# Router logits in single-pass matmuls from hi and lo parts, in a two-layer encoder

### What does this kernel compute?

```python
x = x + mix @ w_out[i]
h = rms_norm(x, ffn_norm[i])
# in ec_moe: 16 experts, each takes its top rows
aff = jax.nn.softmax((hf @ w_router).astype(jnp.float32), axis=-1)
vals, idx = lax.top_k(aff.T, cap)
```

### What does the change do?

The router's weights and the transposed rows are each kept as a hi part (rounded to float32r by ScalarE) and a lo part (the rest, by VectorE), and the product is made by `split_matmul`. The weights are split once at the start of the stage, ahead of the first tile's work on both engines.

```diff
+        r_hi, r_lo = sb("r_hi", [P, KD, E], F32R), sb("r_lo", [P, KD, E], F32R)
...
-        ht = sb("ht", [P, KD, P])
+        ht_hi, ht_lo = sb("ht_hi", [P, KD, P], F32R), sb("ht_lo", [P, KD, P], F32R)
...
             def _(act):
...
-                        act.activation(ht[:], ps_h[:], ACT.Copy).then_inc(ht_done, 1)
+                        act.activation(ht_hi[:], ps_h[:], ACT.Copy).then_inc(ht_done, 1)
+                act.wait_ge(router_loaded, 16)
+                act.activation(r_hi[:], router[:], ACT.Copy).then_inc(r_hi_done, 1)
                 paired(act, TILES, 3, step)
...
             def _(dve):
                 nc.vector.engine_nop().then_inc(logits_done, 1)
+                dve.wait_ge(r_hi_done, 1)
+                dve.tensor_tensor(r_lo[:], router[:], r_hi[:].bitcast(F32), ALU.subtract).then_inc(r_lo_done, 1)
                 dve.wait_ge(subln_loaded, 16)
...
                         dve.scalar_tensor_tensor(h[:, b, :], x[:, b, :], st[:, 20 + b:21 + b], gain_h[:], ALU.mult, ALU.mult).then_inc(h_done, 1)
+                    if on(3):
+                        dve.wait_ge(ht_done, i - 2)
+                        if on(4):
+                            dve.wait_ge(routed, i - 3)
+                        dve.tensor_tensor(ht_lo[:], ps_h[:], ht_hi[:].bitcast(F32), ALU.subtract).then_inc(ht_lo_done, 1)
                     if on(4):
                         dve.wait_ge(routed, i - 3)
...
-                            pe.wait_ge(router_loaded, 16)
-                        pe.wait_ge(ht_done, i - 3)
+                            pe.wait_ge(r_lo_done, 1)
+                        pe.wait_ge(ht_lo_done, i - 3)
                         pe.wait_ge(logits_done, i - 3)
                         for k in range(KD):
-                            mm = pe.matmul(ps_r[:, 0:E], ht[:, k, :], router[:, k, :], start=k == 0, stop=k == KD - 1)
+                            mm = split_matmul(pe, ps_r[:, 0:E], (ht_hi[:, k, :], ht_lo[:, k, :]), (r_hi[:, k, :], r_lo[:, k, :]), k == 0, k == KD - 1)
                         mm.then_inc(routed, 1)
                     if on(3):
                         pe.wait_ge(h_done, i - 2)
                         if on(4):
-                            pe.wait_ge(ht_done, i - 3)
+                            pe.wait_ge(ht_lo_done, i - 3)
```

More of the change, by code:

```diff
@@ L933, in stage_mix @@
         sub_chain, h_chain = sem_("sub_chain"), sem_("h_chain")
+        r_hi_done, r_lo_done, ht_lo_done = sem_("r_hi_done"), sem_("r_lo_done"), sem_("ht_lo_done")
         with nc.Block() as block:
```

### Where does the old version spend its time?

How to read it: one execution, slowest core, us unless ns; L and a number is a source line. 1 busy time by engine, 2 the same in 40 slices (tenths; PEclk the granted TensorE clock), 3 DMA queues, 4 the chain that set the end, 5 groups by cost and what they waited for, 6 DMA issues and landing times. The chain is left out here.

```text
span 4234.5 us, 61256 instructions
## 1 busy us (share of the span) xinstructions
PE 3829.2 (90%) x23524; PEld 3426.0 (81%) x23524; DVE 1417.4 (33%) x2528; ACT 1111.2 (26%) x2110; POOL 181.2 (4%) x274
## 2 busy tenths in 40 slices
PE   5995989896999999997969959898969999999978
PEld 4884868783999999997758848687849999999967
DVE  4555943445100000001355559434351001000013
ACT  3224844322100000001432248443221000000013
POOL 0000000000011110110000000000000011110000
PEclk9997967797999999998989979777979999999989
DMA  5213110132887777784342131102238788777743
GB/s 178 64 61 97 41 49 12 57 111 85 271 246 242 241 233 240 245 250 152 114 139 65 59 97 41 51 13 74 103 107 265 244 245 247 242 236 236 244 141 109
DMA packets 541503, 629.72 MB, mean 149 GB/s; under 512 B 26096, under 2 KB 496240, under 8 KB 541296
## 3 DMA queue, kind: packets, MB, share of 16 engines
q1 hardware_dynamic: 529088, 586.09, 43.7%
q0 software_dynamic: 12288, 41.95, 4.4%
HBM read 551.96 MB, written 81.26 MB: 150 GB/s over the span
## 5 line engine op out<-in xcount | busy, mean ns | idle before, releaser
L1436 PE MATMUL e_ps_w<-e_xt,e_w 128*128 128x160 f32 x8192 | 1127.8, 300 | 1.2 <-ACT e_xt L1328 1.2
L1436 PEld LDWEIGHTS e_ps_w<-e_xt,e_w 128*128 128x128 f32 x8192 | 1119.2, 191 | 2.2 <-issue 1.4
L1436 PE MATMUL e_ps_w<-e_hid,e_w 128*128 128x160 f32 x4096 | 580.2, 300 | 0.0
L1436 PEld LDWEIGHTS e_ps_w<-e_hid,e_w 128*128 128x128 f32 x4096 | 560.8, 190 | 2.0
L1380 DVE TENSOR_TENSOR e_hid<-e_ps_w,e_gate 128x320 f32<-128x320 f32 x128 | 62.9, 491 | 932.3 <-PE e_ps_w L1436 932.3
L87 PE MATMUL p_ps_mm<-p_w_hi,p_ht_hi 128*128 128x512 f32 (+1 forms) x800 | 308.5, 386 | 32.6 <-DVE p_w_lo L287 19.7
L1367 DVE TENSOR_SCALAR e_yp<-e_ps_y,vals 128x256 f32<-128x256 f32 x128 | 61.8, 483 | 735.9 <-PE e_ps_y L1412 735.9
L89 PE MATMUL p_ps_mm<-p_w_hi,p_ht_lo 128*128 128x512 f32 (+1 forms) x800 | 300.0, 375 | 0.0
L88 PE MATMUL p_ps_mm<-p_w_lo,p_ht_hi 128*128 128x512 f32 (+1 forms) x800 | 299.3, 374 | 0.0
L1344 ACT ACTIVATE e_gate<-e_ps_w 128x320 f32<-128x320 f32 x128 | 55.9, 437 | 926.9 <-PE e_ps_w L1436 926.9
L1351 ACT ACTIVATE e_yt<-e_ps_w 128x320 f32<-128x320 f32 x128 | 55.9, 437 | 661.9 <-PE e_ps_w L1436 661.9
(11 more groups left out here) (190 smaller groups left out, 5245.0 us busy)
## 6 DMA issues: line engine op xcount, KB each, us to landing
e_w<-in_w_gate_e SPq DMA_DIRECT2D x128, 1024.0 KB, 5.2
e_w<-in_w_up_e SPq DMA_DIRECT2D x128, 1024.0 KB, 5.7
e_w<-in_w_down_e SPq DMA_DIRECT2D x128, 1024.0 KB, 5.3
p_w_raw<-in_w_in SPq DMA_DIRECT2D x18, 1024.0 KB, 5.4
qkT<-p_qk_st SPq DMA_DIRECT2D x60, 256.0 KB, 2.3
p_x<-y SPq DMA_DIRECT2D x20, 512.0 KB, 3.7
m_x<-y SPq DMA_DIRECT2D x20, 512.0 KB, 4.1
y<-m_x SPq DMA_DIRECT2D x20, 512.0 KB, 2.6
```

The source lines that it names most:

```text
L1436: mm = pe.matmul(ps_w[:, s % 4, m * SLOTS:(m + 1) * SLOTS], w[:, s % RING, k, m * P:(m + 1) * P], (xt if s < 8 else hid)[:, k, :], start=k ...
```

### How fast was the old version?

| | |
|---|---|
| median of 3 runs | 4251.25 us (4249.6 to 4270.22) |
| profiled execution, its own time | 4236.22 us |
| its span | 4234.5 us |
| TensorE busy | 3829.2 us (90%) |
| VectorE busy | 1417.4 us (33%) |
| ScalarE busy | 1111.2 us (26%) |
| granted TensorE clock, mean | 0.921 |
| router product, records | 320 over both layers |
| mixing stage of the first layer | about 804 to 970 us of the span |
| period of one tile in it | 14.4 us (900.10 to 914.50) |
| VectorE idle per tile, up to the second residual add | 4.75 us |

### Faster or slower?

New time over old: 1.0123, so slower.

The changed kernel took 4310.11 us (median of 4 runs, 4302.31 to 4322.23) against 4258.02 us (4 runs of the kernel before, 4249.6 to 4270.22): a ratio of 1.0123, 95% interval 1.0083 to 1.0162. It is slower, by 52 us. The profiled execution has a span of 4320.6 us, against 4234.5 us before.

What follows compares the result with a forecast made beforehand. The prediction took TensorE to bound the mixing stage's steady part, with loads pacing the router product; 14 us of loads, 8 at the start and 10 at the end add 32 us to 4251, giving 4283 us, range 4266 to 4299.

Steps and rivals of the forecast that it cites:

- The loads: Router product in the mixing stage's steady part: 24 loads cost 0.9 us more for each of 8 tiles per layer, 14 us.
- The rival: Router product: short single-pass matmuls at half the spacing, 24 in 1.4 us, giving 4256 us; chance within 0.5% 0.17.
- The start: Mixing stage's start: ScalarE waits for and splits the router's weights before squaring the first tile, 4 us later per layer.
- The clock in the steady part: Steady part of the mixing stage: 24 loads priced at about 2.7 us, with no term for a clock change.
- The drain: Mixing stage's end: last two products each wait 1.2 us for a subtraction, loads add 1 and 1.8 us; 5 us per layer.

### Why was the prediction wrong?

The forecast was 4283 us (4266 to 4299), slower by 32 us; measured were 4310 us, slower by 52 us. The direction was right and the size was not.

**Main cause of the outcome.** The mixing stage is bound by TensorE, and the change puts more into it: eight more weight loads for each tile, longer ends, and a fall of TensorE's clock behind most router bursts. A burst is a tile's 24 router products in a row, 2.8 us. The mixing stages of the two layers together take 55.4 us more in the traces. Of that about 14.5 us are the added loads in the first eight bursts of each layer, 19.6 us the clock falls of the steady part, 7.1 us the start, and 14.2 us the rest of the drain (from the last tile's residual add on, with the last two bursts).

**The loads (forecast 14 us): right.** The step said that eight more loads at 0.11 us cost 0.9 us for a tile. They did, and with products of 16 or of 128 columns alike: the load sets the pace of a narrow matmul. With the product of the rows' lo part and the weights' hi part left out, so that 16 loads remain, a period (the time of one tile) went back to 14.42 us. The rival, that single-pass matmuls of 16 columns follow each other at half the spacing, didn't happen.

**The start (forecast 8 us): right.** The step said that the first tile's work now waits for the router's weights, 4 us a layer. It measured 7.1 us in the changed kernel's trace, 3.1 and 4.0 us, and 9.2 us in the kernel with the lo by hi product left out.

**The clock in the steady part (forecast nothing): the step that failed.** The sum took the burst as 24 times the load's price at the clock of before, 1.00, and put what it does to the clock at nothing, without a reason. But the granted clock went to 0.50 behind 12 of the 14 bursts in the periods counted, while TensorE had no idle time, and each fall cost 1.65 us (the low clock lasted 3.4 us, except where the drain followed on it). Two runs show what does it. With 128 moving columns in each of the 24 products, the loads stayed 0.11 us apart, the clock stayed 1.00 and a tile took 15.3 us in place of 16.95. With the 24 products of 16 columns spread between matmuls of 512 columns the clock stayed 1.00 as well, and the kernel took 4301.4 us where the changed one took 4316.2 beside it (their intervals overlap, but the two mixing stages in the traces are 14.8 us shorter too). So it is 2.8 us of back to back products that move only 16 columns for each load, though TensorE is busy there by the profile. Sixteen such products, 1.8 us, did nothing to the clock in either form. Whether the form has a part in it isn't shown: 24 32-bit records in the kernel before made the clock fall behind 6 of 14 bursts, not 12, but in one trace, and the delay between a burst and its fall drifts from tile to tile, so the count may hang on the time of the bursts too. A 32-bit record does take twice as long for each column as a single pass (8192 records of 160 columns take 1127.8 us, 0.86 ns a column; the projection's 48 single passes of 512 columns take 10.8 us, 0.44 ns a column), which would fit a part of the form.

The Trainium skill, page "TensorE: Matmul & The Clock Gate", section "HAM oscillation — how this bites in real kernels", describes a clock that falls again in every iteration of a kernel, with DMA waits as the cause. The trace agrees with the pattern, a fall of 1.65 us in tile after tile, but not with that cause: PE is busy in every slice of the tile. The Trainium skill, same page, section "What's actually happening", says that the ratio of TensorE's clock gate was only ever seen at two values, half and full; the trace agrees, with 0.50 and 1.00 in all slices but those with a step inside.

**The drain (forecast 10 us): mis-sized.** The step said 2.4 us for two subtractions and 2.8 us for the last two tiles' added loads, per layer; it measured 8.9 and 7.1 us, of which 0.9 belongs to the loads of the eighth tile's burst, counted with the loads above. The subtractions alone cost 3.1 and 2.2 us, in the kernel with the lo by hi product left out. What the step missed is again the clock: the ninth tile's burst was priced at the full clock, as its 1.7 us before had been in the first layer, and ran at the low one in 5.1 us. In the second layer it had run at the low clock before as well (16 records in 3.49 us), which the step left out, so there the clock added less. How much of the drain's low clock the narrow bursts cause isn't shown: with 128 moving columns, with no fall ahead of the drain, it still took 20.5 and 21.0 us, against 21.8 and 21.6.

**Open.** That the burst, not the turns behind it, causes the fall is shown by the kernel with the burst between the halves of the projection (still 14 falls in 16 tiles, now in the burst's last loads or in the wide matmuls behind it). What exactly tips the clock between 16 and 24 narrow products, and why it isn't tipped in every tile (12 of 14 in the changed kernel, 6 of 14 with 24 32-bit records), was not settled.

### What carries over to other kernels?

By the times per column above, three single passes over wide moving data would take 1.3 ns a column and the two 32-bit records of one float32 matmul 1.7 ns: an estimate, which no run here tested as an exchange. With 16 moving columns the weight load is the price of a product, and three single-pass products are three loads where the 32-bit form had two. And a run of narrow products is not only its own length: look at the granted clock of the few microseconds behind it, and if it falls, spread the narrow products among wide ones, or make them wider with columns that nobody reads, which cost nothing in the tile while the load set the pace (128 columns: 15.31 us, as with 16 and no fall). A one-off preparation (here the split of the weights) placed ahead of an engine's first work of a stage made the whole stage wait for its DMA, here 3 to 4 us each time.

### What did the hardware show that was not expected?

- TensorE's granted clock fell to 0.50 with the engine busy all the time: behind 24 single-pass products of 16 columns in 2.8 us (12 bursts of 14, in both traces), not behind 24 of 128 columns in the same time (none), nor behind 16 of 16 columns in 1.8 us (none).
- It mostly fell after the burst: 3.5 us after the burst's first load, in matmuls of 512 columns, in a tile where the burst stood between the halves of the projection; over all falls 2.5 to 4.2 us after it. In the steady part it stayed low for 3.4 us each time.
- Loads of the narrow products weren't hidden between wide matmuls: spread out, three still cost 0.34 us, and a tile took 15.47 us where the same loads in one burst made it 15.3.
